# Two modulation products of a fused two-block transformer kernel, moved to the row transposes ahead of the first MLP

**Profiler page.** One profiled execution on the slowest core, in us unless ns is written; L12 is line 12 of the kernel. 1 busy time (PEld: TensorE's weight loads), 2 busy tenths in 40 slices (PEclk: granted clock), 3 DMA queues, 4 the chain that ended last, 5 costly groups with the idle time before them and its releaser, 6 DMA issues.

```text
span 1444.7 us, 17619 instructions
## 1 busy us (share of the span) xinstructions
PE 1351.6 (94%) x7376; PEld 1117.8 (77%) x7376; DVE 804.4 (56%) x1087; ACT 544.6 (38%) x679; POOL 3.5 (0%) x10
## 2 busy tenths in 40 slices
PE   5999789999999999999999999998789988799998
PEld 4877688899777778877777777887667766699997
DVE  5666565557654455662525252537556664656666
ACT  5363443454431123422121212125455552544432
POOL 0000000000000000000000000000000000000000
PEclk9999879999999999999999999999889998899999
DMA  8537436545544532363535353412121311345441
GB/s 312 188 117 257 165 124 253 200 168 195 213 153 196 204 117 88 138 241 128 222 123 226 123 226 125 149 41 91 34 87 48 116 59 59 117 169 182 174 174 59
DMA packets 23782, 218.93 MB, mean 152 GB/s; under 512 B 3104, under 2 KB 8096, under 8 KB 10656
## 3 DMA queue, kind: packets, MB, share of 16 engines
q1 hardware_dynamic: 21328, 209.80, 39.6%
q10 hardware_dynamic: 1520, 4.98, 0.9%
q0 software_dynamic: 864, 3.15, 0.7%
HBM read 216.87 MB, written 1.05 MB: 151 GB/s over the span
## 4 chain that ended last, share of the span: by engine, by line
PE 78%; DVE 11%; ACT 6%; issue 3%; DMA 1%; ACTq 0%; DVEq 0%
PE bank L454 23%; PE bank L456 22%; PE bank L455 22%; DVE w_lo L1432 4%; PE turned L471 3%; PE mod_ps L492 3%; ACT w_hi L980 2%; DVE scaled L1473 2%; PE bank L861 2%; PE small L867 2%; DMA raw<-in_w_branch 1%; DVE gated L1778 1%; ACT xn L987 1%; PE small L511 1%; DMA raw<-in_w_out 1%
## 5 line engine op out<-in xcount | busy, mean ns | idle before, releaser
L454 PE MATMUL bank<-act_hi,w_hi 128*128 128x256 f32 (+1 forms) x1208 | 400.3, 331 | 8.8 <-DVE act_lo L1457 6.3
L456 PE MATMUL bank<-act_hi,w_lo 128*128 128x256 f32 (+1 forms) x1208 | 396.3, 328 | 0.0
L455 PE MATMUL bank<-act_lo,w_hi 128*128 128x256 f32 (+1 forms) x1208 | 396.2, 328 | 0.0
L1432 DVE TENSOR_TENSOR w_lo<-raw,w_hi 128x2048 fp32r<-128x2048 f32 (+4 forms) x168 | 338.2, 2055 | 89.4 <-ACT w_hi L980 89.3
L980 ACT ACTIVATE w_hi<-raw 128x2048 fp32r<-128x2048 f32 (+4 forms) x168 | 280.0, 1715 | 214.5 <-PE bank L456 175.2
L454 PEld LDWEIGHTS bank<-act_hi,w_hi 128*128 128x128 f32 x1208 | 232.5, 192 | 42.7 <-issue 17.0
L455 PEld LDWEIGHTS bank<-act_lo,w_hi 128*128 128x128 f32 x1208 | 232.6, 193 | 19.7 <-issue 0.7
L456 PEld LDWEIGHTS bank<-act_hi,w_lo 128*128 128x128 f32 x1208 | 232.4, 192 | 19.2
L454 PE MATMUL bank<-w_hi,h_hi 128*128 128x512 f32 x392 | 157.5, 402 | 3.2 <-DVE h_lo L1830 2.1
L455 PE MATMUL bank<-w_lo,h_hi 128*128 128x512 f32 x392 | 155.6, 397 | 0.0
L456 PE MATMUL bank<-w_hi,h_lo 128*128 128x512 f32 x392 | 155.5, 397 | 0.0
(11 more groups left out here) (227 smaller groups left out, 1424.0 us busy)
## 6 DMA issues: line engine op xcount, KB each, us to landing
raw<-in_ffn SPq DMA_DIRECT2D x35, 2048.0 KB, 8.1
raw<-in_mlp SPq DMA_DIRECT2D x24, 2048.0 KB, 8.0
raw<-in_mod_gate SPq DMA_DIRECT2D x7, 2048.0 KB, 8.1
raw<-in_conv_in SPq DMA_DIRECT2D x8, 1536.0 KB, 7.0
raw<-in_w_gates SPq DMA_DIRECT2D x4, 2048.0 KB, 8.4
raw<-in_w_branch SPq DMA_DIRECT2D x4, 2048.0 KB, 7.9
raw<-in_mla_q SPq DMA_DIRECT2D x4, 1152.0 KB, 5.1
raw<-in_w_in SPq DMA_DIRECT2D x2, 2048.0 KB, 13.7
```

The costliest lines, as they stand in the source:

```text
L454: te.matmul(dst, sh, mh, start=(j == 0), stop=False)
L455: te.matmul(dst, sh, ml, start=False, stop=False)
L456: last = te.matmul(dst, sl, mh, start=False, stop=(j == len(terms) - 1))
L1432: ve.tensor_tensor(w_lo[:, s, part], raw[:, at % 2, part], w_hi[:, s, part].bitcast(f32), ALU.subtract).then_inc(lo_ready, 1)
```

**Starting point.**

| what | value |
|---|---|
| time, median of 3 | 1445.06 us (1443.55 to 1445.89) |
| span of the profiled execution | 1444.7 us |
| TensorE matmul busy | 1351.6 us (94%) |
| VectorE busy | 804.4 us (56%) |
| ScalarE busy | 544.6 us (38%) |
| TensorE on the chain that ended last | 78% |
| TensorE busy from 175.8 to 190.7 us | 3.94 of 14.90 us |

**Reference program.**

```python
x = x + _rmsnorm(mix, g_mix_post[l])                  # mix = merged @ w_out
h2 = _rmsnorm(x, g_mlp_pre[l])
ff = jnp.square(jax.nn.relu(h2 @ w_up[l])) @ w_down[l]
x = x + _rmsnorm(ff, g_mlp_post[l])
...
sh1, sc1, g1, sh2, sc2, g2 = jnp.split((silu_c @ mod_w[i] + mod_b[i])[:, None, :], 6, axis=-1)
a_lat = modulate(rms_norm(h_lat, norm_mix_g[i]), sh1, sc1)
```

**Change tried.** The chunks mod_scale 0 and 1 move in `STREAM` from behind the first and the second MLP turn's weights to directly behind the w_out chunks, ahead of all MLP chunks. Their products move in TensorE's program from between the down products of MLP turns 0 and 1 to ahead of `turn_rows(0)` and ahead of `turn_rows(1)`. The programs of the other engines keep their order.

```diff
--- before.py
+++ after.py
@@ -67,10 +67,9 @@
 
     out = [weight("w_in", 0), weight("w_in", 1), weight("w_kv", 0, 2048)] + [weight("w_gates", i) for i in range(4)]
     out += [weight("w_branch", 0), mod("w_branch", 1), weight("w_branch", 2), mod("w_branch", 3), weight("w_out", 0), weight("w_out", 1)]
+    out += [mod("mod_scale", 0), mod("mod_scale", 1)]
     for i in range(4):
         out += [weight("mlp", 6 * i + j) for j in (0, 2, 4, 5)]
-        if i < 2:
-            out += [mod("mod_scale", i)]
     first = [mod("mod_gate0", 0), mod("mod_gate0", 1), mod("mlp", 1), mod("mlp", 3), mod("mlp", 7), mod("mlp", 9)]
     for f in range(KT):
         out += [weight("conv_in", f, 3072)] + first[f:f + 1]
@@ -626,7 +625,9 @@
             rows_chunk()
             rows_chunk()
 
+            mod_product(2, 4)
             turn_rows(0)
+            mod_product(3, 4)
             turn_rows(1)
 
             def up(first=False):
@@ -659,8 +660,6 @@
                 up()
                 te.wait_ge(hidden_ready, n.at("hidden", 2))
                 down()
-                if i < 2:
-                    mod_product(2 + i, 4)
                 if i == 2:
                     turn_rows(0)
                 down()
```

**Outcome.** Run time went up by 1.0%.

The changed kernel takes 1460.88 us (median of 4, 1458.07 to 1462.73) against 1445.47 us (1443.55 to 1447.93) for the kernel before: ratio 1.0104, 95% interval 1.0088 to 1.0121, so 15 us slower (12.7 to 17.5). The profiled execution after spans 1456.3 us; it was the shortest of the four.

What follows compares the result with a forecast made beforehand. A serial chain of split, norms and transposes holds TensorE before the MLP; through the MLP TensorE is the limit. Chain 20.7 + second product 1.1 - products given back 3.8 = 18.0 us slower: 1463.1 us, between 1459.5 and 1467.0 us.

Steps and rivals of the forecast that it cites:

- the slot: Ahead of the MLP: first MLP chunk's load waits for the first moved product, moving the norm chain by 20.7 us.
- the case in which the split does not hold up the norms: Gap before the MLP: load hides behind the norm chain, 3.8 us gained, 1441.3 us; chance of over 0.2% faster 0.02.
- 3.8 us back from the MLP turns: Two saturated MLP turns: taking out both products, one being 1.92 us, gives back 3.8 us.
- no cost for the first product in the gap: Ahead of the transposes: the first moved product fits into TensorE's idle time.
- The second product between the transposes: Between the two transposes: 3.8 us at half clock against 2.75 us idle, so about 1.1 us added.
- The second MLP chunk: In the MLP: its load, issued after the second product, should land during the first up product and cost nothing.
- the main term: Between last w_out and first MLP matmul: the late first MLP chunk moves the whole chain by 20.7 us.
- the 18.0 us forecast: Whole kernel: 20.7 + 1.1 - 3.8 = 18.0 us slower, 1463.1 us.
- the 1.1 us that did not come: Between the two transposes: cost forecast for the second product at half clock, about 1.1 us.

**Why the prediction was right.**

**The main cause is the slot, passed on by program order.** The claim was that the first MLP chunk's load could start only behind the first moved product, and that its split, standing ahead of the norms in ScalarE's and VectorE's programs, would move the whole norm chain by 20.7 us. The load was issued right behind the product, took 8.03 us, and ScalarE idled 29.23 us for it; the first MLP matmul came 20.74 us later after the last w_out matmul than before. With the split alone put behind the norms, and everything else as changed, the kernel took 1444.5 us, 0.9985 of the kernel before instead of 1.0104. That run shows the cause. The prediction had priced the case in which the split does not hold up the norms at 1441.3 us; it came out 3 us above that, since half of the split then stands ahead of the first MLP matmul, which starts 18.64 us after the last w_out matmul instead of 15.87 us. With the first product done one weight chunk earlier, between the two w_out products, the time was 1451.97 us (1.0027), with the same 36.5 us from the product to the first MLP matmul (36.3 in the changed kernel). "Trainium Architecture — The Big Picture" of the Trainium skill, section "Inside one NeuronCore", says that every engine has an instruction stream of its own and that engines meet only through semaphores. The trace agrees: ScalarE's norm of the w_out rows needs nothing of that load, and yet it started only at 189.40 us behind the wait; with the split put behind the norms it started at 170.30 us, ahead of the last w_out matmul. (Of the 29.23 us of idle time a part would have been idle anyway, as the norm's own input was not ready.)

**The products are cheap, and they give back what they took.** The claim was 3.8 us back from the MLP turns and no cost for the first product in the gap. With that product alone moved, so that no MLP load waited for it, the kernel took 1443.14 us, 0.9974 of the kernel before (2.0 to 5.5 us faster): no cost at all. With both products ahead of all transposes, the clock and the waits of the MLP turns were those of the kernel before, and from the first MLP matmul to the turned modulation row behind MLP turn 1 it took 94.02 us (208.73 to 302.75) instead of 98.17 us (190.72 to 288.89): 4.15 us back.

**The second product between the transposes: 1.1 us forecast, nothing measured.** The forecast took it at half clock throughout, 3.8 us against 2.75 us of idle time. It took 2.94 us and not 3.8, and ended at 204.1 us, when the second row tile was ready: the two groups of transposes started 4.77 us apart, against 4.71 us before. The step at fault was doubling the product's full-clock time for its whole length: the clock rose at 203.2 us, within it.

**The clock ahead of the first MLP matmul was left out.** Transposes and the second product kept TensorE busy for 3.90 us from 199.30 us on, and the granted clock rose from 0.50 (1.2 GHz) to full (2.4 GHz) at 203.2 us. From the first MLP matmul to the first down matmul it then took 23.10 us (208.51 to 231.61) instead of 25.45 us (190.72 to 216.17), 2.35 us less. With both products ahead of all transposes, so that TensorE idled 2.75 us between them, the first 5.3 us of the MLP were at half clock again. "TensorE: Matmul & The Clock Gate" of the Trainium skill, section "Part 1: The HAM clock gate", says that the throttled state is the default and that activity releases it. The trace agrees: 0.50 before and 0.99 behind 203.2 us.

**The second MLP chunk did cost something.** The claim was that it would land during the first up product and cost nothing. It did land there, after 10.02 us, its split starting at 214.25 us, 5.7 us behind the first MLP matmul. But VectorE's and ScalarE's programs put this split ahead of the squares of the hidden rows, and those came late: TensorE waited 2.54 us for `h_lo` in the first down product, and ran some 3.5 us at half clock behind it. The step at fault is the conclusion from landing to cost: the work behind the split in two programs was left out, the same chain that the prediction had followed for the first chunk. With this chunk's load issued sooner (both products ahead of the transposes) the wait was gone, and VectorE read the first hidden rows 8.3 us after the first MLP matmul (217.05 us) instead of 12.2 us (220.67 us), though TensorE ran slower at first.

**The sum.** From the last w_out matmul to the turned modulation row behind MLP turn 1 it was 114.04 us before (174.85 to 288.89) and 132.29 us after, 18.25 us more. The terms are 20.74 for the chain, -2.35 for the clock, 2.54 for the wait, 1.6 for the half clock behind it (nine matmuls in 3.71 us, 237.12 to 240.83, instead of 2.11 us) and -4.15 for the products: 18.4 together. So the main term was right to the tenth of a us, but that the 18.0 us forecast were met in this stretch is luck as well: the 1.1 us that did not come and the clock left out on one side, and the wait with its half clock left out on the other, cancel.

The whole kernel lost 15 us (12.7 to 17.5), less than this stretch. In the profiled pair the stretch ahead of the last w_out matmul took 2.95 us less after the change (171.90 against 174.85 us), and the one behind the turned modulation row 3.7 us less (1152.1 against 1155.8 us), and the change touches neither. Kernels with the same program there differ as much from one execution to the next: 171.90, 172.35 and 174.49 us for the first, and 1152.1 to 1157.1 us over the profiles of the changed kernel and its four variants for the second. Whether part of the 3 us between 18.25 and 15 belongs to the change stays open.

**What to carry to other kernels.**

In a ring of load slots, moving a consumer into idle time moves the release of its slot as well: look up which chunk stands one turn of the ring behind it, and when the first engine needs that chunk. Then look at what stands behind that chunk's first wait in the program of each engine that waits: 8 us of load cost 20.7 us here since it began 12.7 us behind the split's old start (counted from the last w_out matmul), and work that did not need it stood behind it. Moving one product (1443.14 us) instead of two (1460.88 us), or the wait behind the independent work (1444.5 us), makes the whole difference between a loss of 15 us and none.

**What was not expected of the hardware.**

TensorE work off the critical path can bring its clock back ahead of the path's own matmuls: with 2.94 us of product between two groups of transposes the first MLP matmuls ran at full clock, with 2.75 us of idle time there instead at half for 5.3 us. In these runs it held only where no long wait followed: with the split put behind the norms the second product stood between the transposes too, but TensorE then waited 6.10 us for the split, and the next 5.3 us were at half clock.

A wait as short as 2.54 us was followed by 3.5 us at half clock. The length of the wait alone does not tell: in the kernel with the split behind the norms TensorE waited 3.48 us ahead of the first transposes (176.7 to 180.2 us), and the clock stayed full behind it (1.00 from 180.2 to 183.2 us).

The load of the second MLP chunk took 10.02 us instead of 8.03, issued 2 us behind the two loads of ScalarE's queue (ctx and g_post, at 201.87 and 202.29 us). With the first product one chunk earlier it took 9.91 us, again 2 us behind them, and with the split behind the norms 11.6 us, issued together with them. That these loads shared the DMA engines with it fits, but was not tried by itself.
